# One function table for tanh and sigmoids of a recurrent tail, later turns of dilated value tiles, output scaled in place

**Profiler page.** How to read it: one execution, slowest core, us unless ns; L and a number is a source line. 1 busy time by engine, 2 the same in 40 slices (tenths; PEclk the granted TensorE clock), 3 DMA queues, 4 the chain that set the end, 5 groups by cost and what they waited for, 6 DMA issues and landing times.

```text
span 3064.8 us, 36911 instructions
## 1 busy us (share of the span) xinstructions
PE 2952.6 (96%) x15064; PEld 2380.5 (78%) x15064; DVE 1486.4 (48%) x2227; ACT 1018.0 (33%) x1667; POOL 287.4 (9%) x379
## 2 busy tenths in 40 slices
PE   7999999999899999999999999998988999999998
PEld 4877788777788888878877778886766688878886
DVE  5657342316755554265555633337555544443333
ACT  3232222213521221255554422224374433332222
POOL 0210010102310000015330200001000000000000
PEclk9999999999999999999999999999999999999999
DMA  6324222111243443112211244322222133323332
GB/s 245 106 66 148 76 65 58 35 31 57 94 136 122 131 124 110 58 47 71 53 52 45 79 128 138 97 89 77 78 69 62 58 87 98 107 86 96 97 97 75
DMA packets 82234, 271.99 MB, mean 89 GB/s; under 512 B 11407, under 2 KB 14777, under 8 KB 81408
## 3 DMA queue, kind: packets, MB, share of 16 engines
q1 hardware_dynamic: 72432, 243.30, 26.2%
q0 software_dynamic: 7280, 16.68, 1.9%
q10 hardware_dynamic: 2352, 9.63, 0.8%
HBM read 267.36 MB, written 8.95 MB: 90 GB/s over the span
## 4 chain that ended last, share of the span: by engine, by line
PE 86%; DVE 6%; ACT 5%; DMA 2%; issue 1%; POOL 0%; DVEq 0%; ACTq 0%
PE bank L645 25%; PE bank L646 24%; PE bank L648 21%; PE bank L650 3%; PE bank L850 3%; PE bank L938 2%; PE bank L928 1%; PE bank L824 1%; PE bank L825 1%; DMA row_w<-in_ada_rows 1%; DVE small L2130 1%; DVE w_lo L1688 1%; PE bank L956 1%; PE bank L675 1%; ACT w_hi L1134 1%
## 5 line engine op out<-in xcount | busy, mean ns | idle before, releaser
L645 PE MATMUL bank<-x_lat_hi,w_hi 128*128 128x512 f32 x2064 | 837.1, 406 | 9.5 <-DVE w_lo L1688 5.7
L646 PE MATMUL bank<-x_lat_lo,w_hi 128*128 128x512 f32 x2064 | 808.4, 392 | 0.0
L1688 DVE TENSOR_TENSOR w_lo<-w_raw,w_hi 128x1024 fp32r<-128x1024 f32 (+3 forms) x410 | 473.3, 1155 | 598.7 <-ACT w_hi L1134 597.8
L648 PE MATMUL bank<-x_lat_hi,w_lo 128*128 128x512 f32 x1802 | 705.6, 392 | 0.0
L1134 ACT ACTIVATE w_hi<-w_raw 128x1024 fp32r<-128x1024 f32 (+3 forms) x410 | 400.7, 978 | 430.7 <-PE bank L650 370.6
L645 PEld LDWEIGHTS bank<-x_lat_hi,w_hi 128*128 128x128 f32 x2064 | 389.7, 189 | 119.2 <-issue 38.4
L646 PEld LDWEIGHTS bank<-x_lat_lo,w_hi 128*128 128x128 f32 x2064 | 390.2, 189 | 76.6 <-issue 4.8
L648 PEld LDWEIGHTS bank<-x_lat_hi,w_lo 128*128 128x128 f32 x1802 | 339.9, 189 | 73.5
L645 PE MATMUL bank<-x_ctx_hi,w_hi 128*128 128x256 f32 x896 | 267.9, 299 | 5.2 <-DVE x_ctx_lo L1760 3.2
L646 PE MATMUL bank<-x_ctx_lo,w_hi 128*128 128x256 f32 x896 | 255.2, 285 | 0.0
L648 PE MATMUL bank<-x_ctx_hi,w_lo 128*128 128x256 f32 x780 | 222.2, 285 | 0.0
(11 more groups left out here) (402 smaller groups left out, 4009.4 us busy)
## 6 DMA issues: line engine op xcount, KB each, us to landing
w_raw<-in_w SPq DMA_DIRECT2D x180, 512.0 KB, 3.6
w_raw<-in_ada SPq DMA_DIRECT2D x84, 512.0 KB, 4.3
w_raw<-in_in SPq DMA_DIRECT2D x62, 512.0 KB, 3.6
w_raw<-in_ret_in SPq DMA_DIRECT2D x48, 512.0 KB, 3.6
w_raw<-in_na_qkv SPq DMA_DIRECT2D x24, 512.0 KB, 3.7
w_raw<-in_w SPq DMA_DIRECT2D x24, 384.0 KB, 3.0
w_raw<-in_ret_out SPq DMA_DIRECT2D x32, 256.0 KB, 2.6
row_w<-in_ada_rows ACTq DMA_DIRECT2D x6, 1024.0 KB, 19.4
```

Source lines behind the costliest of these rows:

```text
L645: matmul(o, hi, x[0][:, k, :], start=k == 0, stop=False)
L646: matmul(o, hi, x[1][:, k, :], start=False, stop=False)
L648: matmul(o, lo, x[0][:, k, :], start=False, stop=False)
L1688: tensor_tensor(w_lo[:, slot, 0:n], w_raw[:, i % NRAW, 0:n], w_hi[:, slot, 0:n].bitcast(F32), ALU.subtract).then_inc(s["w_used"], 1)
```

**Timings so far.**

| what | value |
|---|---|
| time, median of 3 runs | 3059.61 us (3057.04 to 3067.41) |
| the profiled execution's own time | 3066.08 us |
| its span | 3064.8 us, mean granted TensorE clock 0.986 |
| TensorE matmul busy | 2952.6 us (96%) |
| VectorE busy | 1486.4 us (48%) |
| ScalarE busy | 1018.0 us (33%) |
| table loads of L1557, L1562 (tanh, sigmoids) | 4 each, 1.283 us apiece |

**Computes.**

```python
def rg_lru_branch(xb, gb, conv_w, conv_b, w_a, b_a, w_x, b_x, lam):
    ...
    r = jax.nn.sigmoid((jnp.einsum('bsnd,nde->bsne', xr, w_a).reshape(B, S, W) + b_a).astype(jnp.float32))
    ig = jax.nn.sigmoid((jnp.einsum('bsnd,nde->bsne', xr, w_x).reshape(B, S, W) + b_x).astype(jnp.float32))
    log_a = -LRU_C * r * jax.nn.softplus(-lam.astype(jnp.float32))
    a = jnp.exp(log_a)
    bterm = jnp.sqrt(-jnp.expm1(2.0 * log_a)) * (ig * xc.astype(jnp.float32))
    ...
    _, h = lax.associative_scan(combine, (a, bterm), axis=1)
    return (h * jax.nn.gelu(gb.astype(jnp.float32))).astype(xb.dtype)

def hybrid_layer(x, ...):
    h = rms_norm_2(x, g_mix)
    z = h @ w_in
    ...
    qa, ka, va, xb, gb, qc, kc, vc, gates = jnp.split(z, offs, axis=-1)
    ...

def rms_norm_2(x, g):
    xf = x.astype(jnp.float32)
    y = xf * lax.rsqrt(jnp.mean(xf * xf, axis=-1, keepdims=True) + EPS)
    return (y * g.astype(jnp.float32)).astype(x.dtype)

def second_block(x, ..., g_final):
    ...
    return rms_norm_2(x, g_final)
```

**Modification.** Ahead of the tanh of each recurrent tail ScalarE loads the named table `sigmoid_and_others`. `later` puts one `yield` ahead of the pieces that turn the dilated value tiles, on TensorE, VectorE and (as a placeholder) ScalarE. The last scaling writes `h_lat` in place of `tmp` and no longer waits for earlier stores; the stores read `h_lat`.

```diff
--- before.py
+++ after.py
@@ -28,6 +28,7 @@
 ALPHA = 4 ** 0.25
 LN_EPS, RMS_EPS = 1e-5, 1e-6
 LN_EXP = "natural_log_exp_and_others"
+SIGMOID = "sigmoid_and_others"
 NEG = -1e30
 GRID = 64
 ROWS = NLAT // GRID
@@ -292,6 +293,12 @@
             yield
 
 
+def later(pieces):
+
+    yield
+    yield from pieces
+
+
 def at_once(pieces):
     for _ in pieces:
         pass
@@ -1042,7 +1049,7 @@
                         linear((name, jp, i), ONLY_LAT, X, x_ready("mix"), 2)
             for i in range(DIL_GROUPS):
                 linear(("dil_v", jp, i), ONLY_LAT, X, x_ready("mix"), 3)
-                bg.first(dil_v_tiles(jp, i))
+                bg.first(later(dil_v_tiles(jp, i)))
 
         def lru_tail(k):
             yield
@@ -1540,7 +1547,7 @@
             for i in range(DIL_GROUPS):
                 linear(3)
                 evict(("dil_v", jp, i, LAT), vt2[:, :], ACT.Copy, (s["dil_v_turned"], 3 * jp + i))
-                bg.first(iter(range(1)))
+                bg.first(later(iter(range(1))))
 
         def softplus_exp():
             lam = vc("lru_lam", 0, 4)
@@ -1553,6 +1560,7 @@
             r, ig, la, sq = (lru[n][k % 2][:, :] for n in ("r", "ig", "a", "s"))
             u = lru["u"][k % 2]
             yield
+            nc.scalar.preload_act_table_set(SIGMOID)
             A.wait_ge(s["lru_cubic"], 3 * k + 3)
             activation(u, u, ACT.Tanh, scale=(2 / np.pi) ** 0.5).then_inc(s["lru_tanh"], 1)
             yield
@@ -1900,11 +1908,10 @@
 
             def begin(k):
                 V.wait_ge(s["inverse"], NORM_AT[name, LAT] + 1)
-                if k >= 2 and stored:
-                    V.wait_ge(s[f"stored_out{k % 2}"], 16 * (k // 2))
-                elif k >= 2:
+                if k >= 2 and not stored:
                     V.wait_ge(s["x_lo"], X_BASE[name, LAT] + k - 1)
-                scalar_tensor_tensor(tmp[:, k % 2, 0:NLAT], H[LAT][:, k, :], vc(gain, k), total[LAT],
+                dst = h_lat[:, k, :] if stored else tmp[:, k % 2, 0:NLAT]
+                scalar_tensor_tensor(dst, H[LAT][:, k, :], vc(gain, k), total[LAT],
                                      ALU.mult, ALU.mult).then_inc(s["rms_scaled"], 1)
 
             def end(k):
@@ -2695,7 +2702,7 @@
             nc.sync.dma_start(w_raw[:, i % NRAW, 0:n], block).then_inc(s[f"loaded_w{i % NRAW}"], 16)
         for k in range(KD):
             S.wait_ge(s["rms_scaled"], RMS_BASE["final"] + k + 1)
-            nc.sync.dma_start(out[:, k, :], tmp[:, k % 2, :]).then_inc(s[f"stored_out{k % 2}"], 16)
+            nc.sync.dma_start(out[:, k, :], h_lat[:, k, :]).then_inc(s[f"stored_out{k % 2}"], 16)
         for i in range(2):
             S.wait_ge(s[f"stored_out{i}"], 16 * (KD // 2))
 
```

**Forecast.** Outside the places of the change TensorE was taken to bound the kernel, busy 96% of the span. Likeliest 6 us from the last recurrent tail and 2.5 from the end made 8.5 us: 3051 us, range 3045 to 3058.

**Outcome.** New time over old: 0.9963, so close to no change.

| | before | after |
|---|---|---|
| time, median of 7 runs each | 3063.11 us (3057.04 to 3067.41) | 3051.04 us (3048.44 to 3052.97) |
| ratio | | 0.9963, 95% interval 0.9953 to 0.9973 |
| span of the profiled execution | 3064.8 us | 3051.7 us |

The kernel is faster by 0.37% (0.27 to 0.47%): 1 - 0.9963 of 3063.11 us is 11.3 us, with 8.3 to 14.4 us as the interval. The runs of before are the three of the table ahead of the prediction and four more, taken beside the changed kernel; their median lies 3.5 us above that of the three.

A forecast was written before the change was run, and what follows sets the result against it.

The forecast's parts named there:

- the forecast's 6 us for the recurrent stretch: Last recurrent tail: wait and lost clock come back, less a deduction; 4 to 7 us saved, likeliest 6.
- The 5.67 us wait and the lowered clock behind it: Last recurrent tail: TensorE's 5.67 us idling until `vt` is evicted goes, and some 2 us of clock come back.
- The shift of the tails by one tick: Recurrent tails: the earlier pair's extra yield puts the eviction ahead of the exponentials, so the whole 5.67 us goes.
- The first three tails hold no such wait, so their saved loads are worth nothing: Recurrent tails before the last: no TensorE wait for the eviction there, so dropped table loads save nothing.
- 1.28 us on this path: Last recurrent tail, ahead of the `vt` eviction: one of two table loads is dropped, saving 1.28 us.
- I take off 1 us: Ahead of the next attention: the tail's last steps come later, costing 1 us.
- The strongest counter-case: Tail's scan passes the drain, next attention waits at lowered clock: 6 us more than saved, 3066 us; slower 0.04.
- The end, "1.5 to 4.5 us, likeliest 2.5": Last scaling: three store waits, 4.5 us in all, go, but eight stores may queue; likeliest 2.5 us saved.
- One table for both functions: Recurrent tails: tanh and sigmoids fit one table, so one of two loads per tail goes, 1.28 us.

**Why the prediction was right in its number, and wrong in four of its terms.**

**The main cause.** The change takes TensorE's idle time out of the recurrent stretch and the waits for stores out of the end. In the traces the stretch from the first dilated attention to the start of the second (2177 to 2328 us of the kernel before) is 5.55 us shorter: TensorE's wait of 5.67 us for the first value tile to be turned and its wait of 3.28 us for a weight's low part are gone, and in all it idles 11.55 us there instead of 17.45. The part from the first scaling to the end takes 7.67 us instead of 12.27. With the old output put back alone, the end took 12.30 us again and the kernel 3056.26 us instead of 3051.04. With the extra yields taken out alone, the named table still saved 5.06 us in the stretch; with the table taken out alone, the yields saved 3.06 (up to the last product only 2.47 and 1.99 are left of these, against 5.85 of the whole change, as later products ran at a lower clock in these two profiles). Both overlap in the same waits, and by the times (3053.07 and 3054.76 us) the two cannot be ranked.

**The number.** The forecast was 3051 us, 8.5 us less than the 3059.61 us known then; 3051.04 was measured. But the larger set of runs of before has a median of 3063.11 us, so the measured gain is 11.3 us (8.3 to 14.4) and 10.15 us by the traces. That the number fits so closely is luck, twice over. The time known then lay 3.5 us under the larger set's median, and the forecast gain 2.8 us under the measured one, which nearly cancel. And the forecast's 6 us for the recurrent stretch (its terms, 5.67 of wait and 2 of clock less 1, add up to 6.67) came near the measured 5.55 only because 3.37 us of gain that it left out were outweighed by 5.51 us of loss, where it had taken off 1. Between the two likely outcomes the forecast leant the other way, to a change within 0.3% (0.54 against 0.42 for more); it is 0.37%, with an interval of 0.27 to 0.47%.

**The 5.67 us wait and the lowered clock behind it: right.** The forecast took the wait for the eviction of the first value tile, and about 2 us of lost clock, to vanish: 7.67 us. The product that holds the turn became 7.69 us shorter, the clock there 1.00 instead of 0.67. The shift of the tails by one tick happened as forecast, with the eviction ahead of the exponentials. That this shift was needed for it is wrong: with the yields of the first pair left out the eviction stayed behind the exponentials, and the wait was still only 0.85 us.

**"The first three tails hold no such wait, so their saved loads are worth nothing": wrong.** TensorE waited 3.28 us at 2256.56 for a weight's low part. In VectorE's fixed order that subtraction stands behind the four-tap convolution of the recurrent branch, and ScalarE and VectorE hand the tail's steps to each other ahead of it: before, VectorE had waited 1.28 us at 2247.06 for the sigmoids that stand behind the dropped load, and three further steps of the tail, of 1.8 us, stood ahead of the convolution. With the extra yields these three come behind the subtraction. A wait named after the weights was, by its place, a wait in the tails. The wait is gone after the change; it is 1.35 us with the table alone and 2.31 with the yields alone; the stretch of the tails gave 3.37 us, where nothing was forecast.

**"1.28 us on this path" for a dropped load: mis-sized.** With the table alone the first tile's wait fell by 2.78 us. Before, ScalarE's split of the next weight block began 0.15 us after the start of the last matmul of the first value product; with the table alone it began 1.27 us ahead of that matmul. So ScalarE was 1.42 us further ahead before the last tail's own load came, which added to 1.28 makes 2.70 of the 2.78. That this lead stems from the tail before is likely by the order of work, but no run isolated it.

**"I take off 1 us" for the tail's last steps coming later: mis-sized.** The start of the second attention lost 4.06 us and the first attention, which was thought untouched, 1.45. At the second, VectorE still had the scan and the steps around it to do when the attention's scores were ready; TensorE's wait for the bias to be added to the scores grew from 0.58 to 3.28 us, and the clock behind it was 0.53 instead of 1.00. At the first, TensorE idled no longer than before (3.54 us instead of 3.64), but the same 280 matmuls took 1.55 us more: the clock was 0.87 in the first 13.2 us, 1.00 before. With the old output put back alone, the same stretch lost 1.36 us at full clock, by idling 4.96 us. With the yields of the first pair left out, both losses are gone (+0.04 and -0.01 us). The strongest counter-case had named this mechanism, but at 6 us more than all that is saved; it came at 4.06 us, less than the stretch gained.

**The end, "1.5 to 4.5 us, likeliest 2.5": mis-sized.** 4.60 us came. The fear was that eight stores queue behind each other. They hardly did: the eight scalings take 5.39 us instead of 10.18, and the span ends 2.28 us after the last one (3051.7 - 3049.42) instead of 2.09 (3064.8 - 3062.71), so 0.19 us is all that the stores take back. In the window from 3044.00 the DMA moved 273 GB/s, against 171 in the last 12.3 us before. A store with at most one other in flight took about as long: before, the first scaling ended at 3053.28 and the one waiting for its store began at 3055.50, 2.22 us later; the median store took 2.1 us from issue to landing before and 2.2 after. Windows after, the end:

```profile
3044.00:3051.70 7.70, 0.00 (x0) 0.00 (x0) 5.39 (x8) 0.00 (x0) 0.00 (x0) 0.61 0.73 273
```

The Trainium skill, page "DMA: Bandwidth & Descriptors", section "Anatomy of one DMA — SWDGE (gpsimd) path", puts most of the fixed cost of about 2.0 us of a transfer issued by GpSimd into the confirmation that the data has landed, and not into moving it. The stores here are issued by SP; their two intervals of 2.22 and 2.28 us agree with a fixed delay that overlaps between stores; that it is the confirmation, no run here shows.

**One table for both functions: right.** The tanh of the tail and the sigmoids run behind a single load in each of the four tails, and ScalarE has 1663 instructions instead of 1667. The Trainium skill, page "ScalarE: Activation LUTs", section "Table sets: the hidden batching unit", lists tanh beside sigmoid in `sigmoid_and_others`; the trace agrees. Its section "What ACT_TABLE_LOAD costs" counts about 2.66 us for each switch, 1283 ns of load and a drain. The load is 1.283 us here, but a drain of that length does not show: before, the load of 2288.45 began 0.01 us after the split ahead of it ended (2287.39 and 1.05), and the sigmoid began 0.02 us after the load, 1.31 us after the split's end. With the table alone, the sigmoid began 0.10 us ahead of the split's end (2279.07 against 2278.12 and 1.05), so a switch held ScalarE up by 1.41 us. The 2.78 us above could be taken for one such switch; the 1.42 us by which ScalarE was ahead already before it speaks against that.

**What to carry to other kernels.**

Where engines hand small steps to each other in a fixed order, list each wait of the bottleneck engine in the stretch with its time and place before calling a saving worthless: a wait for a weight can be caused by the work that stands ahead of that weight on another engine. Moving pieces later by a tick moves everything queued behind them as well, and what is then left over is done where the queue is drained, ahead of the next attention; yield only where the wait is (in this stretch the yields of the pair without one cost 3.08 us net, though the times of the kernels with and without them, 3051.04 and 3049.79 us, cannot be told apart). A final store of an operand that is no longer needed can go from its own place, without a ring of two buffers.

**What the runs showed of the hardware.**

From one profile to another, the granted clock can differ by 1.6 us worth of work at a place where program and waits are the same. At 2128 us, far ahead of the changed code, TensorE had waited 1.80 us before and 1.77 us after for a weight's low part, and the same product then took 6.97 us up to its last matmul (2128.13 to 2135.10) against 5.38 (2127.08 to 2132.46). The window of the kernel before:

```profile
2128.00:2135.00 7.00, 6.87 (x23) 5.49 (x24) 2.34 (x3) 0.66 (x1) 0.00 (x0) 0.76 0.62 225
```

The same window after:

```profile
2128.00:2135.00 7.00, 7.00 (x33) 5.75 (x32) 1.75 (x3) 1.55 (x2) 0.00 (x0) 1.00 0.68 225
```

At 0.76 the core started 23 matmuls, at 1.00 it started 33. At the product of 2135.10 us, ahead of all changed code, the five other profiles lead the one of before by 0.09 to 7.21 us. The kernel with the yields of the second pair alone has a span of 3046.9 us, 17.9 us under that of before, but 7.21 of these lie ahead of anything that differs. Hence the comparison of counterparts, product by product, rather than of spans. The length of a wait alone did not settle the clock behind it either: in the kernel before, the wait of 3.28 us at 2256.56 was followed by a clock of 1.00 (2256.60 to 2262.00), in the changed kernel the one of 3.28 us at 2304.80 by 0.53.
